# TensorE's program from the mixers on, written into both branches of the first expert stage, with its last modulation products ahead of the first transposes

**Trace summary.** One profiled execution on the slowest core, in us unless ns is written; L12 is line 12 of the kernel. 1 busy time (PEld: TensorE's weight loads), 2 busy tenths in 40 slices (PEclk: granted clock), 3 DMA queues, 4 the chain that ended last, 5 costly groups with the idle time before them and its releaser, 6 DMA issues.

```text
span 2049.6 us, 68398 instructions
## 1 busy us (share of the span) xinstructions
PE 1951.5 (95%) x31337; PEld 1567.6 (76%) x31337; DVE 649.2 (32%) x1411; ACT 170.3 (8%) x369; POOL 17.3 (1%) x66
## 2 busy tenths in 40 slices
PE   6999999999999989999999999998999999999996
PEld 4787468777777857648776577588999989989895
DVE  5586333222222232164332523530011110111104
ACT  2002010000000002000000110010000000000000
POOL 1000000000000000000000000000000000000000
PEclk9999999999999999999999999999999999999998
DMA  9998559999999995327766733279999999999992
GB/s 350 314 389 330 214 215 397 420 422 423 421 421 425 420 398 213 142 77 276 261 213 233 267 109 123 103 289 392 411 389 413 405 406 415 403 413 406 405 364 114
DMA packets 179139, 656.00 MB, mean 320 GB/s; under 512 B 16212, under 2 KB 20724, under 8 KB 170868
## 3 DMA queue, kind: packets, MB, share of 16 engines
q1 hardware_dynamic: 170528, 647.41, 80.5%
q0 software_dynamic: 1456, 5.24, 0.7%
q10 hardware_dynamic: 7076, 2.20, 0.5%
HBM read 653.76 MB, written 1.05 MB: 319 GB/s over the span
## 4 chain that ended last, share of the span: by engine, by line
PE 90%; DVE 5%; DMA 3%; issue 2%; SPq 0%; DVEq 0%; ACT 0%
PE ps L1844 88%; DMA ring<-in_moe_w_gate_dram 2%; PE ps L1852 1%; DMA ring<-in_w_ada_dram 1%; DVE stat L1103 0%; DVE arena L1508 0%; DVE arena L1303 0%; DVE hT L991 0%; DVE x L1212 0%; DVE tok L978 0%; DVE tok L1211 0%; DVE newton L971 0%; DVE hT L1086 0%; DVE x L1097 0%; DVE arena L1177 0%
## 5 line engine op out<-in xcount | busy, mean ns | idle before, releaser
L1844 PE MATMUL ps<-arena,ring 128*64 128x80 f32 (+2 forms) x25216 | 877.5, 230 | 23.2 <-issue 18.1
L1844 PEld LDWEIGHTS ps<-arena,ring 128*64 128x64 f32 (+1 forms) x25216 | 859.8, 138 | 50.3 <-issue 40.4
L1844 PE MATMUL ps<-hT,ring 128*128 128x256 f32 (+1 forms) x1680 | 359.4, 385 | 4.2 <-DVE stat L995 2.2
L1844 PEld LDWEIGHTS ps<-hT,ring 128*128 128x128 f32 (+1 forms) x1680 | 308.2, 189 | 51.0 <-issue 2.5
L1844 PE MATMUL ps<-ring,arena 128*64 128x512 f32 (+1 forms) x880 | 273.8, 595 | 1.5 <-DVE stat L1774 1.1
L1844 PE MATMUL ps<-arena 128*128 128x128 f32 (+6 forms) x1576 | 209.1, 307 | 14.0 <-DVE arena L1711 5.6
L1844 PEld LDWEIGHTS ps<-ring,arena 128*64 128x64 f32 (+1 forms) x880 | 104.5, 159 | 150.8 <-issue 147.2
L1844 PEld LDWEIGHTS ps<-arena 128*128 128x128 f32 (+4 forms) x1576 | 138.3, 166 | 67.6 <-issue 31.1
L1469 DVE MEMSET ps<- 128x480 f32 x68 | 28.9, 425 | 278.5 <-ACT arena L742 273.6
L1844 PE MATMUL ps<-ring,hT 128*128 128x512 f32 (+2 forms) x256 | 87.6, 500 | 0.0
L1844 PEld LDWEIGHTS ps<-ring,hT 128*128 128x128 f32 x256 | 46.1, 190 | 38.1 <-issue 36.2
(11 more groups left out here) (325 smaller groups left out, 797.9 us busy)
## 6 DMA issues: line engine op xcount, KB each, us to landing
ring<-in_moe_w_gate_dram SPq DMA_DIRECT2D x128, 704.0 KB, 8.0
ring<-in_moe_w_up_dram SPq DMA_DIRECT2D x128, 704.0 KB, 9.2
ring<-in_moe_w_down_dram SPq DMA_DIRECT2D x176, 512.0 KB, 10.5
ring<-in_w_gate_dram SPq DMA_DIRECT2D x32, 2048.0 KB, 14.8
ring<-in_w_up_dram SPq DMA_DIRECT2D x32, 2048.0 KB, 14.1
ring<-in_w_down_dram SPq DMA_DIRECT2D x32, 2048.0 KB, 12.3
ring<-in_w_in_dram SPq DMA_DIRECT2D x19, 2048.0 KB, 13.9
ring<-in_w_ada_dram SPq DMA_DIRECT2D x12, 2048.0 KB, 15.7
```

The lines of the kernel that those rows point to most:

```text
L1844: ins = pe.matmul(*args, **kw)
```

**Starting point.**

| what | before |
|---|---|
| median of 3 runs | 2058.37 us (2050.76 to 2059.92) |
| the profiled execution | 2051.38 us, its span 2049.6 us |
| TensorE products busy (PE) | 1951.5 us, 95% of the span |
| VectorE busy (DVE) | 649.2 us, 32% |
| ScalarE busy (ACT) | 170.3 us, 8% |
| chain of waits that ended last, by engine | PE 90%, DVE 5%, DMA 3%, issue 2% |
| DMA rate, mean | 320 GB/s |
| DMA rate in slices 24 to 26 of 40 (1179 to 1332 us) | 109, 123, 103 GB/s |

**Computes.**

```python
def first_block(x, c, ...):
    mod = silu(c) @ w_ada + b_ada
    ...
    x = x + g2 * hierarchical_moe(h, ...)         # 32 experts of width 512, two per token
    return rms_norm(x, final_g)

def second_block(x, c, ...):
    cond = silu(c)
    for layer in range(2):
        sh1, sc1, g1, sh2, sc2, g2 = split(cond @ ada_w[layer] + ada_b[layer], 6)
        u = x * (1 + sc1) + sh1
        mix = mixer(u, w_in[layer], ...)          # short convolution and gated linear attention
        x = layernorm(ALPHA * x + (1 + g1) * mix)
        u = x * (1 + sc2) + sh2
        ff = dense_swiglu(u) if layer == 0 else moe_swiglu(u)   # 8 experts of width 2816, two per token
        x = layernorm(ALPHA * x + (1 + g2) * ff)
    return x
```

**Patch.** TensorE's code behind the first expert stage becomes a function, `from_mixers`, written out at the end of either branch of that stage; it used to stand once, behind both. The counts that the program keeps while it is written out (ring, groups) are put back between the two. In the first layer the three products, their turns and their additions come ahead of the transposes on TensorE, and correspondingly on ScalarE and VectorE. VectorE's wait for its own addition goes, since `transposed` waits for the same counter.

```diff
 # ScalarE
             for layer in range(2):
+                if layer == 0:
+                    ada_copies(1, 9, ADA_CHUNKS)
                 act.wait_ge(H["scale_ready"], 3 + 2 * layer)
                 if layer == 0:
                     transposed(shift_col)
                 else:
                     transposed_by_tile(A_MIX[1] - 1)
-                if layer == 0:
-                    ada_copies(1, 9, ADA_CHUNKS)
 # VectorE
                     modulation(colC[:, 0, :], None, SC1, SH1, 1)
+                    ada_columns(1, 8, ADA_CHUNKS)
                     transposed(scale_col, shift_col)
-                    ada_columns(1, 8, ADA_CHUNKS)
-                    dve.wait_ge(v_free, nv[0])
 # TensorE
-            def first_experts():
-                assert r.seq == MOE1_SEQ
-                at = r.loop(NE1 // 2, 6)
-                settled()
-                flag = pe.value_load(fits[0:1, 0:1], min_val=0, max_val=1)
-                with pe.If(flag == 1):
-                    first_slots(PH[0], at, CAP1)
-                with pe.Else():
-                    first_all(PH[0], at)
+            def from_mixers():
+
+                for layer in range(2):
+                    if layer:
+                        tile_transposes(x, 1 + 4 * layer, FILL[1], True)
+                    else:
+                        ada_product(1, 9)
+                        bank = gv_()
+                        ada_turn(1, 8, bank, 0)
+                        ada_product(1, 10)
+                        ada_product(1, 11)
+                        for c in range(9, ADA_CHUNKS):
+                            last = ada_turn(1, c, bank, 4 * (c - 8))
+                        last.then_inc(v_full, 1)
+                        token_transposes(x, 1 + 4 * layer)
+                    hT_ready(3 + 2 * layer)
...
             find_slots(0, NE1)
             pe.wait_ge(H["mix_ready"], 1)
-            first_experts()
-            for layer in range(2):
-                if layer:
-                    tile_transposes(x, 1 + 4 * layer, FILL[1], True)
-                else:
-                    token_transposes(x, 1 + 4 * layer)
-                if layer == 0:
-                    ada_product(1, 9)
-                    bank = gv_()
-                    ada_turn(1, 8, bank, 0)
-                    ada_product(1, 10)
-                    ada_product(1, 11)
-                    for c in range(9, ADA_CHUNKS):
-                        last = ada_turn(1, c, bank, 4 * (c - 8))
-                    last.then_inc(v_full, 1)
-                hT_ready(3 + 2 * layer)
...
+            assert r.seq == MOE1_SEQ
+            at = r.loop(NE1 // 2, 6)
+            settled()
+            flag = pe.value_load(fits[0:1, 0:1], min_val=0, max_val=1)
+            counted = r.seq, list(r.loads), list(r.summed), nv[0], na[0]
+            with pe.If(flag == 1):
+                first_slots(PH[0], at, CAP1)
+                from_mixers()
+            r.seq, r.loads, r.summed, nv[0], na[0] = counted
+            with pe.Else():
+                first_all(PH[0], at)
+                from_mixers()
```

More of the change, by code:

```diff
@@ L2518, in find_slots, with features @@
                 keep_busy(5, layer == 1)
+            def from_mixers():
[13 more added lines that the diff above has]
+                    hT_ready(3 + 2 * layer)
+                    pe.wait_ge(got_layer, 64 * (layer + 1))
+                    feature_major(glow_w, h_rhs, (0,), gv_(), cols=lambda f: 0, m=16).then_inc(v_full, 1)
+                    def features():
+                        s = take()
+                        for g in range(2):
+                            feature_major(slot(s, KD, CH), h_rhs, (2 * g, 2 * g + 1), gv_()).then_inc(v_full, 1)
+                        free()
+                    s = take()
+                    w = slot(s, KD, CH)
+                    for g in range(2):
+                        feature_major(w, h_rhs, (2 * g, 2 * g + 1), gv_()).then_inc(v_full, 1)
+                    bank = gv_()
+                    token_major(h_lhs, w, 0, T, 2 * T, bank)
+                    token_major(h_lhs, w, 1, T, 2 * T, bank, at=T).then_inc(v_full, 1)
+                    free()
+                    pe.wait_ge(H["glow_ready"], layer + 1)
+                    bank = gv_()
+                    for t in range(TT):
+                        last = mm(ps[:, bank, t * T:(t + 1) * T], glT[:, t * P:(t + 1) * P], gkw2[:, :],
+                                         start=True, stop=True)
+                    last.then_inc(v_full, 1)
+                    features()
+                    pe.wait_ge(H["gk_ready"], layer + 1)
+                    bank = ga_()
+                    for f in range(2):
+                        for t in range(TT):
+                            last = mm(ps[:, bank, f * T + t * P:f * T + (t + 1) * P], gk[:, t, f * P:(f + 1) * P],
+                                             chunk_triu[:, :], start=True, stop=True)
+                    last.then_inc(a_full, 1)
+                    bank = ga_()
+                    for t in range(TT):
+                        last = mm(ps[:, bank, t * T:(t + 1) * T], chunk_tril[:, :], gk[:, t, :], start=True, stop=True)
+                    last.then_inc(a_full, 1)
+                    s = take()
+                    for t in range(TT):
+                        token_major(h_lhs, slot(s, KD, CH), t, 0, CH, gv_()).then_inc(v_full, 1)
+                    free()
+                    pe.wait_ge(H["gla_in"], layer + 1)
+                    for par in range(2):
+                        base, bank = DK * par, gv_()
+                        for t in range(TT):
+                            for f in range(2):
+                                at = (2 * t + f) * P
+                                last = mm(ps[:, bank, at:at + P], k2T[base:base + DK, f, t * P:(t + 1) * P],
+                                                 q2T[base:base + DK, f, t * P:(t + 1) * P], start=True, stop=True)
+                        last.then_inc(v_full, 1)
+                    for c in range(3):
+                        bank, rb, t = gv_(), CK * (c % 2), c // 2
+                        for hd in range(GH):
+                            ob, f = DK * (hd % 2), hd // 2
+                            last = mm(ps[ob:ob + DK, bank, f * DV:(f + 1) * DV],
+                                             k_tok[rb:rb + CK, t, hd * DK:(hd + 1) * DK],
+                                             v2[rb:rb + CK, t, hd * DV:(hd + 1) * DV], start=True, stop=True)
+                        last.then_inc(v_full, 1)
+                    features()
+                    features()
+                    pe.wait_ge(H["gla_scores"], layer + 1)
+                    pe.wait_ge(H["states_ready"], layer + 1)
+                    for par in range(2):
+                        base, bank = DK * par, gv_()
+                        for t in range(TT):
+                            for f in range(2):
+                                at = (2 * t + f) * P
+                                hd = 2 * f + par
+                                last = mm(ps[:, bank, at:at + DV], scT[:, par, 2 * t + f, :],
+                                          v2[:, t, hd * DV:(hd + 1) * DV], start=True, stop=False,
+                                          skip_group_check=True)
+                                for c in (2 * t, 2 * t + 1):
+                                    if c == 0:
+                                        continue
+                                    ob = CK * (c % 2)
+                                    last = mm(ps[ob:ob + CK, bank, at:at + DV],
+                                              q2T[base:base + DK, f, c * CK:(c + 1) * CK],
+                                              state[base:base + DK, c - 1, f, :], start=False, stop=True,
+                                              skip_group_check=True)
+                        last.then_inc(v_full, 1)
+                    s = take()
+                    for t in range(TT):
+                        token_major(h_lhs, slot(s, KD, CH), t, 0, CH, ga_()).then_inc(a_full, 1)
+                    free()
+                    gates(layer + 1)
+                    cuts = [take(), take()]
+                    pe.wait_ge(H["conv_ready"], layer + 1)
+                    banks = [[ga_() for _ in cuts] for t in range(TT)]
+                    for t in range(TT):
+                        for half, s in enumerate(cuts):
+                            for k in range(4):
+                                mm(ps[:, banks[t][half], :], cbT[:, k, t * P:(t + 1) * P], slot(s, KD, CH)[:, k, :],
+                                   start=(k == 0), stop=False, skip_group_check=True)
+                    for t in range(TT):
+                        pe.wait_ge(H["o_normed"], 2 * layer + t + 1)
+                        transposes(lambda j: o_tok[:, t, j * P:(j + 1) * P], 4, P, gv_()).then_inc(v_full, 1)
+                    for t in range(TT):
+                        pe.wait_ge(H["ya_ready"], 2 + 2 * layer + t)
```

(108 more changed lines are left out.)

**Predicted.** TensorE was taken to bound the kernel where the change acts, except for one gap before the next stage's transposes. 2058.4 less 4.7 gave about 2053.7 us, with nothing for the jumps; predicted 2053.5 us, range 2046 to 2060.

**After the run.** New time over old: 1.0116, so slower.

The changed kernel takes 2083.27 us (median of 4 runs, 2067.71 to 2097.09). The kernel before took 2056.52 us in the same comparison (4 runs, 2050.76 to 2059.92). The ratio is 1.0116, with a 95% interval of 1.0085 to 1.0146: the change made the kernel slower.

The account below looks back on a forecast made before the run.

Parts of the forecast that it names:

- The gap filled by the modulation products: Between first expert stage and next stage's transposes: 7.5 us of modulation products move into TensorE's wait for the norm; 4.7 us gained.
- The jump over the other branch: Behind the first expert stage: the second copy removes this TensorE jump where no norm would now hide it; counted as nothing.
- The longer jump that the prediction expected at the end of the kernel: At the very end, beside VectorE's last norm: the second copy adds a longer jump on TensorE; counted as nothing.
- The second copy is not run; I give both nothing: TensorE's program: the flag picks one branch; the jump removed behind the first experts and the one added at the end count nothing.
- strongest rival: Second experts' loops, elsewhere in a longer program: code fetch doubles 19.7 us of unexplained waits, about 2073.4 us; slower-side chance 0.07.

**Why the prediction was wrong.**

Wrong: forecast were 2053.5 us, a range of 2046 to 2060 and a chance of 0.07 for slower by over 0.5%. Measured were 2083.27 us, ratio 1.0116 (1.0085 to 1.0146).

**The main cause.** The change moved TensorE's loop of the second experts to another place within the blocks of code, one at which its jump back can miss, that is, wait for code to be fetched again. (Code arrives in transfers of 16 KB, taken as 256 instructions. The place is how far into such a block the head of the loop stands, counted from where it stands in the kernel before; the changed kernel has it at 80.) In the profiled execution three of six jumps back took 6.7 to 7.2 us in place of 0.8 to 0.9, nine blocks were fetched again each time, and the turn with the jump lost 10.5 to 11.6 us; 32.7 us in all, beside the 33.4 us by which the span grew. An estimate for the launches: 32.7 less the 5.6 gained at the boundary is 27.1 us, where the medians differ by 26.8; how many jumps missed in the launches without a trace is not known. The kernel before with nothing but 80 instructions added, early in TensorE's program where TensorE idles for its first weights, showed three such jumps, at place 78, and took 2081.36 us (ratio 1.0103, 1.0066 to 1.0141). The changed kernel with 209 instructions added at that spot showed none, at place 29, and took 2051.32 us (ratio to the kernel before 0.9978, 0.9959 to 0.9998).

**The gap filled by the modulation products: right.** The three modulation products and their turns were to run while VectorE takes the norm of x. The forecast was 4.7 us gained, from 759.5 to 767.0 for the products and 772.1 for the first product on hT. From VectorE's last addition to that product the traces show 17.4 us before and 11.7 after, 5.6 us gained. The size was 0.9 us off; the forecast kept the time of the 16 transposes, which took 3.29 us before at a granted clock of 0.58 behind 7.5 us of idleness, and took 1.97 us at 1.00 behind busy work. That the rest of the kernel moves along fits the changed kernel with the 209 instructions added: the whole launch is 4.5 us faster by the ratio (0.0022 of 2056.87 us; the interval is 0.4 to 8.4 us). In the trace of the changed kernel itself some 4 us of the gain were gone before the second experts, most of it at a granted clock of 0.50.

**The jump over the other branch: judged hidden behind the norm in the kernel before, and rightly; it is what the copies are for.** In the kernel before, that branch, at 759.5 us, took 6.26 us in the trace's records, and the norm of x covered it. With the products ahead and the program written once, TensorE waited out 6.4 us before the first product, and the kernel took 2059.74 us (ratio 1.0008, 0.9983 to 1.0032). With the copies and the old order the branch is not there, but nothing is gained by that, since TensorE waits for the norm anyway: 2084.81 us (ratio 1.012, 1.007 to 1.0171), with three slow jumps back. The longer jump that the prediction expected at the end of the kernel took 3.55 us, and the shorter one there before 3.82, and TensorE was done 8.7 us before the end in both: giving it nothing was right.

**"The second copy is not run; I give both nothing": the step that failed.** It is true that the copy is not run, but TensorE's executed copy now stands ahead of the other branch's code and no longer behind it. The loop's head moved forward by several hundred instructions, as did everything else behind the first experts' slots. (A count of the written program, with four instructions for each float32 product, says 721, which would be place 47; the trace has it at 80, so that count is off by some 30.) The prediction named this as its strongest rival, a fetch of code in the second experts at 2073.4 us, and priced it at a doubling of 19.7 us of unexplained waits. Those waits did go from 19.7 to 43.5 us. It was 9.9 us short of the measured 2083.27, and its chance was put at 0.07. What the price left out is what a jump back costs where its code is not held: in the first miss the wait at the jump (6.1 us), shorter ones behind it (2.8 us) and 1.7 us more in the rest of the turn, which has a stretch at a granted clock of 0.50.

A warning was at hand. The loop is about 1630 instructions long by the same kind of count, 6.4 blocks, and the trace before shows it running five turns with no transfer of code, so the blocks that hold it stay where they are; how close that is to what the engine can hold wasn't asked. The Trainium skill, in "Runtime: NRT & Kernel Launch", section "Instruction fetch mechanics", gives TensorE room for 2048 instructions, refilled in blocks of 256. The trace agrees with the size of a block (61 transfers of code, 1.00 MB, in the kernel before). By that figure, an estimate, a loop of 6.4 blocks has little room to spare in eight. The same section of the Trainium skill says that a taken branch to a target outside the current window of two pages forces a fetch before execution goes on. The trace agrees with a branch that waits for a fetch (6.26 us at 759.5 us), but not with the two pages: in the kernel before the jump back spans more than six blocks, took 0.21 us and fetched nothing. The section has no rule for the place at which such a loop misses, and the runs show that the place matters.

**What stays open.** That the place decides is shown; how it does is not. Why three jumps of six miss is not known, nor which: the kernel with the copies and the old order missed at its third, fourth and fifth, the changed kernel and the kernel before with 80 instructions added at their first, second and fifth. A number of misses that varies from launch to launch would fit the spread of the changed kernel, 2067.71 to 2097.09 us over 4 launches, but that isn't shown, and the kernel before spreads from 2052.13 to 2068.03 us over 25 by itself. Where the bad stretch of places begins between 41 and 78 and ends between 80 and 128 wasn't measured.

**What to carry to other kernels.**

A change that adds, removes or moves code ahead of a long hardware loop changes where the loop stands in the blocks of code, and can cost more than it gains at its own spot: look for idle "issue" time at the jump back and for transfers on the instruction queue inside the loop, in the trace before and in the one after. If they are there, shift the loop by some tens of instructions, placed where the engine idles anyway, and measure again before judging the change; here the loop missed at place 78 and no longer at 128. The loop of these runs is about 1630 instructions long, and no other length was measured. The jump over the first experts' other branch took 6.2 to 6.3 us in each trace that has it, so work that should follow a branch at once has to stand in the branch.

**What the runs showed of the hardware that was not expected.**

- A loop of about 1630 TensorE instructions missed at places 78 and 80, and not at 0, 29, 41 or 128 of 256 (each read to some ten instructions), with the same work in it. At a bad place it missed in three of six jumps in each of three profiled executions.
- A jump that had to wait for its code lasted several times as long as the transfer of a block: 6.17 to 6.26 us for the forward jump over the first experts' other branch (five traces), 5.30 to 7.39 us for a slow jump back (nine in three traces), 3.32 to 3.82 us for the jump over the second experts' other branch at the end of the kernel (eight traces). A block in the loop of the changed kernel took 0.9 to 1.8 us to arrive, by the records of the transfers. A jump back whose code was held took 0.21 us.
- A miss refetches more than the head: nine blocks in the turn that follows, so that waits of 0.5 to 1.7 us come behind the first one.
- The transposes that followed 7.5 us of idleness took 3.29 us at a granted clock of 0.58, and 1.97 us right behind other products at 1.00.
- The same wait of 2.8 us, until 834.68 us before and 833.35 after, was followed by a granted clock of 1.00 in one trace and of 0.50 in the other.
